# A hybrid layer's kernel: when key pages, weight halves and loads come, a ring of four key pages, and level masks that go to memory and back

## What was changed

1. `split_after`: unit 11 of the projection weights is split behind group 21, with unit 10, in the place of behind group 22 (and group 22 no longer splits ahead of its side steps).
2. `m["late"]`, on ACT and DVE: the splits of the two W_out units stand at the end of their groups, behind the group's second tick of side steps.
3. Loads of attention A (`kt`, `qt` of two heads) come two ticks earlier and don't wait for `go_made`.
4. Pages 33 to 57: POOL's multiply of page v waits until page v - 1 is reduced.
5. The ring of pages 80 to 115 has four places; product and reduction follow one step later than before. The two new places are the lower 4 KB of the masks. So SP stores the masks to memory behind the sample rows of dv (`kept_lmask`, 512 KB), page 82 waits for that store and for recurrence A's picks, and the load step of recurrence part 1 brings the masks back behind the reduction of page 115; its first pick waits for them.
6. One more step of the keys of part 1 stands in the first of its two stretches of ticks (38 for 37), so that pages from 118 on come a step earlier.
7. `mixload`: the four loads of mixing B's rows, three ticks later.

```diff
-    table = {..., 21: [10], 22: [11], 24: [12], 27: [13],
+    table = {..., 21: [10, 11], 24: [12], 27: [13],
...
                 sp.dma_start(a["v_sample"], zs[:, 2, :]).then_inc(sem("kv_stored"), 16)
+                sp.wait_ge(sem("zs_rooted"), 2)
+                sp.dma_start(a["lmask"], m["lmask"][:, :, :]).then_inc(sem("kv_stored"), 16)
...
-            if g in (START["gg"] + 3, START["gg"] + 4):
-                m["late"]["scalar"](act, g - START["gg"] - 3)
...
             if ticks_of(g) == 2:
                 beside(TICK[g] + 1)
+            if g in (START["gg"] + 3, START["gg"] + 4):
+                m["late"]["scalar"](act, g - START["gg"] - 3)
...
-            units_first = g in (START["gv"] - 3, START["gv"] - 2, START["dk"] + NTILE)
+            units_first = g in (START["gv"] - 3, START["dk"] + NTILE)
...
-            if g in (START["gg"] + 3, START["gg"] + 4):
-                m["late"]["vector"](dve, g - START["gg"] - 3)
...
             if ticks_of(g) == 2:
                 beside(TICK[g] + 1)
+            if g in (START["gg"] + 3, START["gg"] + 4):
+                m["late"]["vector"](dve, g - START["gg"] - 3)
...
         sp.dma_start(g_in[:, :, :, :], a["gla_in"][first]).then_inc(g_arrived, 16)
+        if part:
+            sp.wait_ge(sem("k_used"), KEY_STRETCHES[3][0])
+            sp.wait_ge(sem("once_in"), 32)
+            sp.dma_start(m["lmask"][:, :, :], a["lmask"]).then_inc(sem("once_in"), 16)
...
         def pick(c, group):
+            if part and (c, group) == (first, 0):
+                dve.wait_ge(sem("once_in"), 48)
...
-            for x in ("o_summed", "state_summed", "go_made"):
+            for x in ("o_summed", "state_summed"):
                 sp.wait_ge(sem(x), CHUNKS)
...
-                 (58, (204.6875, 162.6875, 184.6875), 0, 1, 2), (80, (202.6875, 204.6875), 3, 1, 2),
+                 (58, (204.6875, 162.6875, 184.6875), 0, 1, 2), (80, (202.6875, 204.6875, 5.75, 7.75), 3, 2, 3),
...
+                if v == KEY_STRETCHES[2][0] + 2:
+                    sp.wait_ge(sem("kv_stored"), 64)
+                    sp.wait_ge(sem("level_picked"), 8 * CHUNKS)
...
                 pool.wait_ge(page_in[i], n)
+                if 33 <= v < 58:
+                    pool.wait_ge(k_used, v)
...
-        put("loadA", [t0 - 2, t0 + 1])
+        put("loadA", [t0 - 4, t0 + 1])
...
-        put("keysB", [t0 + 2 + 41 * i // 37 for i in range(37)])
-        put("keysB", [late + (t1 - late) * i // (side["keysB"]["steps"] - 37) for i in range(side["keysB"]["steps"] - 37)])
+        put("keysB", [t0 + 2 + 41 * i // 37 for i in range(38)])
+        put("keysB", [late + (t1 - late) * i // (side["keysB"]["steps"] - 38) for i in range(side["keysB"]["steps"] - 38)])
...
-        put("mixload", [t1 + 57 + 2 * i for i in range(4)])
+        put("mixload", [t0 + 120 + 2 * i for i in range(4)])
```

More of the change, by code:

```diff
@@ L127, in split_after @@
 def split_after(g):
-    table = {1: [4], 2: [5], 9: [6], 11: [7], 12: [8, 9], 21: [10], 22: [11], 24: [12], 27: [13],
+    table = {1: [4], 2: [5], 9: [6], 11: [7], 12: [8, 9], 21: [10, 11], 24: [12], 27: [13],
              32: [14, 15], 33: [16], 35: [17], 41: [18, 19], 43: [20], 45: [21], 50: [22, 23]}
@@ L409, in stored @@
             sp.wait_ge(st_out[b], 16 * stores_before("dv", NTILE, b))
-        sp.wait_ge(sem("kv_stored"), 48)
+        sp.wait_ge(sem("kv_stored"), 64)
     def tensor(pe, beside):
@@ L3512, in program @@
                             ("zq", (NS, W)), ("up_low", (FT * KEPT_GROUPS, P, D_MODEL)), ("dn_low", (FT * KEPT_GROUPS, P, D_MODEL)),
-                            ("gla_in", (NTILE, P, 3, 2, P)), ("og", (SEQ, W))):
+                            ("gla_in", (NTILE, P, 3, 2, P)), ("og", (SEQ, W)), ("lmask", (P, 8, P))):
             a[name] = nc.dram_tensor("kept_" + name, shape, FP32, kind="Internal").ap()
```

## The computation

```python
h = rmsnorm(x, norm_mix_g)
gq, gk, gv, gg, glr, dq, dk, dv = split(h @ w_in)
log_a = log_sigmoid(glr @ w_gk2 + b_gk) / 16          # forget gate
S_new, o_g = gla(gq / 8, gk, gv, log_a)               # recurrence over tokens, state S
o_g = rmsnorm(o_g, gla_norm_g) * silu(gg)
o_d = (softmax(q1 k1^T) - lam * softmax(q2 k2^T)) v   # q, k = rmsnorm(dq), rmsnorm(dk); causal
o_d = rmsnorm(o_d, diff_norm_g) * (1 - lambda_init)
x = x + concat(o_g, o_d) @ w_out
x = x + relu(rmsnorm(x, norm_ffn_g) @ w_up) ** 2 @ w_down
```

## Where the time went without the edit

| what | value |
|---|---|
| median of 3 runs | 1372.2 us (1371.47 to 1374.15) |
| profiled execution | 1378.11 us |
| its span in the profile | 1376.4 us |
| mean granted clock of PE | 0.996 |
| PE busy | 1348.7 us (98%) |
| DVE busy | 902.8 us (66%) |
| ACT busy | 578.2 us (42%) |
| POOL busy | 393.1 us (29%) |
| DMA | 239.30 MB, mean 174 GB/s |

### Profiler output for the unedited kernel

How to read it: one execution, slowest core, us unless ns; L and a number is a source line. 1 busy time by engine, 2 the same in 40 slices (tenths; PEclk the granted TensorE clock), 3 DMA queues, 4 the chain that set the end, 5 groups by cost and what they waited for, 6 DMA issues and landing times.

```text
span 1376.4 us, 23928 instructions
## 1 busy us (share of the span) xinstructions
PE 1348.7 (98%) x8605; PEld 1124.2 (82%) x8605; DVE 902.8 (66%) x1619; ACT 578.2 (42%) x1075; POOL 393.1 (29%) x395
## 2 busy tenths in 40 slices
PE   9999999999999999999999999999999999999998
PEld 8777878776777777776777777667999999999998
DVE  6468668836658877747667565534376665878785
ACT  7563333414545563623235241323444453434532
POOL 3647424425423544343000000000242202332130
PEclk9999999999999999999999999999999999999999
DMA  9467644444344574657486576873454564133301
GB/s 325 118 195 220 221 142 136 138 137 125 97 156 162 192 258 129 221 188 260 153 272 225 191 253 187 297 228 135 169 192 166 203 225 153 57 119 108 108 32 63
DMA packets 125544, 239.30 MB, mean 174 GB/s; under 512 B 13601, under 2 KB 46658, under 8 KB 125426
## 3 DMA queue, kind: packets, MB, share of 16 engines
q1 hardware_dynamic: 116226, 213.64, 47.3%
q10 hardware_dynamic: 9200, 24.13, 5.1%
HBM read 197.64 MB, written 40.09 MB: 173 GB/s over the span
## 4 chain that ended last, share of the span: by engine, by line
PE 82%; DVE 7%; DMA 4%; ACT 3%; issue 2%; SPq 1%; POOL 0%; ACTq 0%; DVEq 0%; POOLq 0%
PE ps L87 23%; PE ps L89 22%; PE ps L88 22%; PE ps L1553 2%; PE ps L1372 2%; PE ps L3370 2%; PE ps L1590 2%; DMA raw_dn<-in_w_down 1%; DMA kr<-in_cache_k 1%; DMA vr<-in_cache_v 1%; DVE sd L3124 1%; PE ps L1574 1%; DVE uw_l L2079 1%; DVE wl L828 1%; PE ps L423 1%
## 5 line engine op out<-in xcount | busy, mean ns | idle before, releaser
L3135 POOL TENSOR_TENSOR kr<-kr,qb 128x512 f32<-128x512 f32 x128 | 174.6, 1375 | 165.0 <-DMA kr<-in_cache_k 164.1
L87 PE MATMUL ps<-x2hB,uw_h 128*128 128x264 f32 (+1 forms) x512 | 145.2, 284 | 0.7 <-DVE x2lB L2923 0.7
L88 PE MATMUL ps<-x2lB,uw_h 128*128 128x264 f32 (+1 forms) x512 | 144.7, 283 | 0.0
L89 PE MATMUL ps<-x2hB,uw_l 128*128 128x264 f32 (+1 forms) x512 | 144.5, 282 | 0.0
L87 PE MATMUL ps<-part_h,fh 128*128 128x264 f32 (+1 forms) x448 | 127.9, 285 | 0.0
L89 PE MATMUL ps<-part_h,fl 128*128 128x264 f32 (+1 forms) x448 | 127.0, 283 | 0.0
L88 PE MATMUL ps<-part_l,fh 128*128 128x264 f32 (+1 forms) x448 | 126.9, 283 | 0.0
L2908 DVE TENSOR_TENSOR xt<-xt,ps 128x264 f32<-128x264 f32 (+1 forms) x224 | 87.3, 422 | 35.8 <-PE ps L89 35.6
L87 PE MATMUL ps<-uh,dh 128*128 128x512 f32 x256 | 105.2, 411 | 4.2 <-DVE xt L2227 1.8
L3124 DVE TENSOR_REDUCE sd<-kr 128x8 f32<-128x512 f32 x128 | 84.8, 675 | 36.1 <-POOL kr L3135 36.0
L87 PE MATMUL ps<-x2hA,uw_h 128*128 128x512 f32 x256 | 105.2, 411 | 0.0
(11 more groups left out here) (392 smaller groups left out, 3426.4 us busy)
## 6 DMA issues: line engine op xcount, KB each, us to landing
kr<-in_cache_k SPq DMA_DIRECT2D x128, 256.0 KB, 3.4
raw_up<-in_w_up_units SPq DMA_DIRECT2D x64, 512.0 KB, 4.8
vr<-in_cache_v SPq DMA_DIRECT2D x128, 256.0 KB, 3.5
raw_dn<-in_w_down SPq DMA_DIRECT2D x32, 512.0 KB, 6.5
raw_dn<-in_w_down ACTq DMA_DIRECT2D x32, 512.0 KB, 5.5
raw<-in_w_in_units SPq DMA_DIRECT2D x23, 512.0 KB, 5.8
raw_up<-in_w_out_units SPq DMA_DIRECT2D x16, 512.0 KB, 4.2
kept_up_low<-uw_l SPq DMA_DIRECT2D x14, 512.0 KB, 6.0
```

The source lines that it names most:

```text
L87: pe.matmul(out, lh, rh, start=first and n == 0, stop=False, skip_group_check=onto)
L88: pe.matmul(out, lh, rl, start=False, stop=False, skip_group_check=onto)
L89: ins = pe.matmul(out, ll, rh, start=False, stop=last and n == len(ks) - 1, skip_group_check=onto)
L3135: pool.tensor_tensor(k[:, :], k[:, :], qb[v // PAGES][:, :], ALU.mult).then_inc(k_multiplied, 1)
```

## Measured

Faster: a run takes 0.59% less time than it did.

| | before | after |
|---|---|---|
| median | 1374.09 us (1371.33 to 1378.25, 9 runs) | 1365.85 us (1362.52 to 1368.30, 9 runs) |
| ratio, 95% interval | | 0.9941 (0.9927 to 0.9955) |
| profiled execution, its span | 1378.11, 1376.4 us | 1365.37, 1363.7 us |

The change makes the kernel 8.2 us faster, where 14.1 were forecast: the time is inside the range (on its upper side, 1365.85 of at most 1367), right in its sign, and the forecast gain was too large by 5.9 us. It lies outside the 1354 to 1362 that my own forecast had a chance of 0.65 for, and next to rival 1's 1365. Of the 7.7 us between the forecast 1358.1 and 1365.85, 1.9 come from the start: the median of before is 1374.09 here, and I had taken 1372.2. The two profiled executions differ by 12.7 us, half again as much as the medians: part of what I read in the first profile belongs to that execution and not to the kernel.

What follows compares the result with a forecast made beforehand. TensorE was taken as the bound, busy 1348.7 of 1376.4 us, leaving 27.7 us and the clock to win. Gains of 16.8 less 0.5, 1.0 and a 1.2 discount left 14.1: median 1358.1 us, range 1353 to 1367.

Steps and rivals of the forecast that it cites:

- rival 1: Stalls only move: a wait that goes bares the next one; half of the gain, 7 us, 1365 us; chance 0.19.
- B: Multiply's wait, pages 33 to 57: ends GpSimd's burst, PE's 3.1 us `at_sb` wait and a dip: 4.6 us; price 1.0.
- slower rival: GpSimd's 25 multiplies ordered behind VectorE reductions collide with the recurrence's chain, up to 28 us lost, 1385.1 us; chance 0.03.
- C: Attention A's kt and qt loads issued 13 us earlier: PE's `qt` wait at 302.1 and a dip go, 3.7 us.
- D: Two late W_out splits go behind attention A's softmax steps, ending a PE wait of 1.2 us: gain 1.2 us.
- A: Unit 11 split one group earlier, shortening PE's 2.64 us `wl` wait and saving a clock dip: 2.5 us.
- E: Ring of four ends VectorE's page waits that reached PE ahead of two attention B waits near 502: 1.4 us.
- H: Mixing B's loads leave the stream of value pages, where PE waited 1.6 us for one: gain 1.6 us.
- rival 3: The ring buys nothing because DMA engines are full and SP issues in order; masks cost 1.5 us; 1361.8 us; chance 0.13.
- F: Ring of four ends the late product at 591.89 and PE's following 1.0 us wait for `xt`: gain 1.0 us.
- G: Pages from 118 on loaded a step earlier, at 620 to 645: 0.8 of 3.0 us of PE waits gained.
- The clock: Three clock dips behind PE idle times of 2.2 us or more; 1.5 us saved for each, within A, B and C.

Runs made afterwards that it cites:

- b_only: Before with only the multiply's wait for the previous page's reduction, pages 33 to 57: 1369.97 us, ratio 0.9966.
- front4: Before with changes 1 to 4 alone (unit 11 earlier, late splits later, kt and qt earlier, the multiply's wait): 1365.61 us, ratio 0.9938.
- before_again: The kernel before, unchanged, run again for a second profile: 1373.93 us, ratio 1.0003; profile span 1368.4 us.
- after_hold: The kernel after, with the load of weight unit 14 held back by two groups: 1362.63 us, ratio 0.9921 to before.
- rear3: Before with changes 5 to 7 alone (ring of four with masks' round trip, earlier key step, later mixing B loads): 1374.75 us, ratio 0.9999.
- a_hold: Before with unit 11 split a group earlier and unit 14's load held back by two groups: 1373.27 us, ratio 0.9988.
- after_37: The kernel after with change 6 undone (37 key steps, not 38, in the first stretch): 1365.41 us, ratio 0.9933 to before.

## Review

### Why the prediction was right, and where it was too large

**B** was right in place and cause: in the profiles +3.0 and +1.4 where I had 3.1 and 1.5. b_only measures B together with its price: 4.7 us (2.9 to 6.5 by the interval) where I had 4.6 - 1.0 = 3.6; the rows give 3.0 + 1.4 - 0.7 = 3.7. The slower rival, that the multiply's new wait moves the collisions to worse places, is refuted: what 25 new waits add reaches PE at one place in every profile, with 0.66 us of lead. **C and D** together: 4.9 forecast, 4.0 measured.

**A** is the step that failed: "1.1 us of idle time stay. Gain 2.6 - 0.5 - 1.1 = 1.0, and the dip". At the place itself the sum comes out near by luck. front4 is 1.4 us ahead of before_again there, 1.6 lost and 2.9 won: the evacuation cost 1.6 and not 0.5, and no idle time stayed. The 1.6 has its source in the two splits ahead of it, which I had taken at 1.2 us each; the second took 2.31 us beside two multiplies of GpSimd. In after they are

```profile
126.36 3.45 DVE L830 TENSOR_TENSOR wl<-raw,wh 128x1024 fp32r<-128x1024 f32 x2
```

And I followed PE for one group and no further. 25 us on, the recurrence starts from a transfer, and PE had 1.5 us of room there in the profile that I read, and none in the next. Alone A is worth nothing (1.0007), with the others nothing that can be told (0.9938 with, 0.9937 without). That is the first rival, "a wait that goes bares the next one", at a place where I had not priced it. In after `g_in` landed 1.3 us later than before, 5.0 us behind its last store; after_hold's 3.4 puts part of that on the second weight load, an effect of the same edit that I had costed at nothing without naming it.

**E to H** failed too (rival 3): "With two pages more in flight both go: 1.4 and 1.0 us." F's 1.0 went. E's stayed in another form: the ring ends the wait for `attn_t` at 502 and lengthens both waits for `p1b`, since GpSimd's multiplies now fall on the splits ahead of the maximum. G and H were read from one execution: in the second profile of the same kernel 1.65 us of H and 1.9 of G's 3.0 were not there. I had discounted E, G and H by a third because they rest on landing times; of G and H nearly all was due. That rear3 is at 0.9999 with F's 1.0 won fits what its ledger shows against it, -1.1 at E and -0.4 at the masks. Rival 3's own reason, full DMA engines, isn't what the rows show at E.

**The clock** is the third: I took 1.5 us for each of three dips, "since no long idle time is left". A dip costs what I took (7 or 8 matmul intervals of 0.43 us for 0.23), and each one ahead of the end came with a wait of PE of 0.8 us or more, but not every wait brought one. At B, with waits of 2.9 to 3.1 us, it was there in 5 of 5 profiles; at A (1.7 to 2.7 us) in 2 of 5, at C (2.0 to 2.9) in 1 of 6; at 165, front4 dipped after 1.6 us, a_hold after 0.9 and after_37 after 1.9, and after waited 1.9 and did not. So B's dip was worth its full price, and those of A and C a fraction of it.

By kernels, the forecast of 14.1 was A 2.5, B less its price 3.6, C and D 4.9, the rear 3.1. Measured were 0, 4.7, 4.0 and 0, with 2 to 3 us of uncertainty on each difference, which add up to 8.7 against the 8.2 of the change. So both rivals 1 and 3 came true in part, and the time stayed inside the range because I had drawn that up to rival 1's. My sum for rival 3 has a slip as well: E, F and G after the discount are 2.5 and not 2.7 us.

### What to carry to other kernels

Before a wait in one profile becomes a term of a sum, look whether it stands in a second profile of the same kernel. Here the waits made by a queue of instructions repeated in every profile, and those made by landing times in full DMA queues and the dips of the clock at the shorter waits did not. A gain on the critical engine holds only up to the next point that a transfer pins, so read the room there (here 13.0 against 11.5 us, and 11.5 in the second profile) before counting it. An engine that is freed from waiting for data meets other instructions than before. Where it shares something with the engine that the critical one waits for, try an order between the two first: here one semaphore wait was worth 4.7 us, and deeper buffers nothing that could be measured.

### What the runs showed of the hardware

A two-input VectorE instruction can be held by more than one GpSimd multiply. In before, one factor took 4.19 us, from 267.04 to 271.22, over three multiplies of 1.25 to 1.28 us, and the next 1.38 us beside the fourth, where 0.22 each are usual; in before_again one took 4.00 us over three, and the instruction behind it (L1266) 1.52 for 0.41. The Trainium skill, SBUF — State Buffer, "Who interferes with whom", has the exclusion of the two right, and that reductions are not touched: in before the key pages' reductions that ran beside a multiply took 0.676 us in the mean (53 of them), those that ran beside none 0.675 (66). That whoever waits gets its turn after one instruction, as I had read the rule, isn't so in these rows.
